# Latent-attention scores split into row-packed content and rotary products, in one attention encoder layer

## The edit

The content features of two heads lie on the two halves of the rows, and the rotary features of four heads on the four quarters, with the rotary key repeated four times. A score is now the sum of two products in one bank: a content product on 64 rows and a rotary product on 32 rows. Two content products stand next to each other, as do four rotary ones, and four banks hold scores (SM), of which even pairs begin with the content products and odd pairs with the rotary ones. The weights of the two up-projections are reordered on the host in their columns. Keys turn in one group of four blocks a tile, queries in one of four and one of two. The query turns of tiles 2 and 3 move into latent steps 1 and 2, and the side turns of the neighbourhood queries, keys and sums of squares move among later steps. The latent output has one bank (OM) and is read in two halves; nav has one bank. Cut to its core (`-` before, `+` after):

```diff
-        kT = at(48, H, SEQ, parts=QK)
-        qT = at(93, H, SEQ, parts=QK)
+        kTn, kTr = at(48, H // 2, SEQ), at(107, SEQ)
+        qTn, qTr = at(93, H // 2, SEQ), at(101, H // 4, SEQ)
...
-        q_sb = at(124, T, H, QK)
-        k_sb = at(80, T, H, QK)
+        q_sb = at(124, T, H * QK)
+        k_sb = at(80, T, H * NOPE)
+        k_rep = at(88, T, 4, ROPE)
...
+        SM = [bank[2], bank[3], bank[4], bank[6]]
         SB = [bank[2], bank[3]]
         RB = [bank[5], bank[4], bank[4], bank[2]]
         OB = [bank[4], bank[5]]
+        OM = bank[5]
...
-        SIDE_A = {9: ("nak", 0, 0), 10: ("nak", 2, 0), 11: ("naq", 0, 0), 13: ("naq", 2, 0)}
-        SIDE_B = {4: ("ms", 0, 0), 8: ("ms", 0, 1), 9: ("nak", 1, 0), 10: ("nak", 3, 0), 11: ("naq", 1, 0),
-                  12: ("ms", 0, 2), 13: ("naq", 3, 0)}
+        SIDE_A = {1: ("q", 2, 0), 2: ("q", 3, 0), 9: ("naq", 0, 0), 10: ("naq", 2, 0), 12: ("nak", 0, 0), 13: ("nak", 2, 0)}
+        SIDE_B = {1: ("q", 2, 1), 2: ("q", 3, 1), 5: ("ms", 0, 0), 9: ("ms", 0, 1), 10: ("naq", 1, 0), 11: ("naq", 3, 0),
+                  12: ("nak", 1, 0), 13: ("ms", 0, 2), 14: ("nak", 3, 0)}
...
-        order += [(w, t, b) for t in range(T) for w in ("k", "q") for b in range(2)]
+        order += [("kr", 0, 0), ("k", 0, 0), ("q", 0, 0), ("q", 0, 1), ("k", 1, 0), ("k", 2, 0), ("q", 1, 0), ("q", 1, 1),
+                  ("k", 3, 0)]
...
-            return bank[2 + i % 4] if i < NAV else bank[6 + i % 2]
+            return bank[2 + i % 4] if i < NAV else bank[7]
+
+        def mixed(half, t, part=1):
+
+            return 2 * T + t + 1 if half else 2 * t + part + 1
...
+            def rope_keys_turned():
+                p = turn["kr", 0, 0]
+                act.wait_ge(s_tp, p + 1)
+                nc.scalar.copy(kTr, TPB[p % 2][:, :]).then_inc(s_tpa[p % 2], 1)
+
+            def keys_turned(t):
+                p = turn["k", t, 0]
+                act.wait_ge(s_tp, p + 1)
+                nc.scalar.activation(kTn[:, :, t * P:(t + 1) * P], TPB[p % 2][:, :].rearrange("p (a b) -> p a b", a=4),
+                                     ACT.Copy, scale=cols[:, C_KG:C_KG + 1]).then_inc(s_tpa[p % 2], 1)
+
+            def queries_turned(t, b):
+                p = turn["q", t, b]
+                act.wait_ge(s_tp, p + 1)
+                if b == 0:
+                    last = nc.scalar.activation(qTn[:, :, t * P:(t + 1) * P],
+                                                TPB[p % 2][:, :].rearrange("p (a b) -> p a b", a=4), ACT.Copy,
+                                                scale=cols[:, C_QG:C_QG + 1])
+                else:
+                    last = nc.scalar.activation(qTr[:, :, t * P:(t + 1) * P],
+                                                TPB[p % 2][:, 0:2 * P].rearrange("p (a b) -> p a b", a=2), ACT.Copy,
+                                                scale=QK ** -0.5)
+                last.then_inc(s_tpa[p % 2], 1)
 
             def na_turned(name, t):
                 dst, col = (nakT, C_NK) if name == "nak" else (naqT, C_NQ)
...
+            def out_squares(t, part):
+
+                act.wait_ge(s_oe, mixed(0, t, part))
+                if part == 0:
+                    act.wait_ge(s_osum, t)
+                nc.scalar.activation(osq[0][:, 2 * part:2 * part + 2, :],
+                                     OM[:, 2 * part * P:2 * (part + 1) * P].rearrange("p (a b) -> p a b", a=2), ACT.Square,
+                                     scale=NAW ** -0.5).then_inc(s_osq, 1)
...
                 s = e - 1
+                if s % 4 == 2:
+                    out_squares(s // 4, 0)
                 if s % 4 == 0 and s > 0:
-                    out_squares(0, s // 4 - 1)
+                    out_squares(s // 4 - 1, 1)
+                if s % 4 == 3 and s > 0:
+                    projection("nav", s // 4, nav, NAW)
                 exps(2 * e)
-                if s == 9:
+                if s == 12:
                     act.wait_ge(s_bm, 1)
                 if s in SIDE_A:
-                    na_turned(*SIDE_A[s][:2])
+                    side_turned(SIDE_A[s])
                 exps(2 * e + 1)
                 for u in (2 * e, 2 * e + 1):
                     scaled(u, Pb[u % 2])
-                if s in SIDE_B and SIDE_B[s][0] in BY_ACT:
-                    na_turned(*SIDE_B[s][:2])
-                if s % 4 == 0 and s > 0:
-                    projection("nav", s // 4 - 1, nav, NAW)
+                if s in SIDE_B:
+                    side_turned(SIDE_B[s])
             projection("nav", T - 1, nav, NAW)
 
...
+            nc.vector.tensor_copy(k_rep, kpr.unsqueeze(2).to_broadcast([P, T, 4, ROPE])).then_inc(s_krep, 1)
...
+            def mix_out(t, part):
 
                 for parity in range(2):
-                    dve.wait_ge(s_pv[parity], (MU * half + (t + 1) * H) // 2)
-                col = C_OUT + 4 * half
-                nc.vector.tensor_tensor(mixTB if half else mixTA[t],
-                                        OB[t % 2][:, :].rearrange("p (a b) -> p a b", a=4),
-                                        cols[:, col:col + 4].unsqueeze(2).to_broadcast([P, 4, P]),
+                    dve.wait_ge(s_pv[parity], 4 * t + 2 * part + 2)
+                col = C_OUT + 2 * part
...
+                if s % 4 == 2:
+                    mix_out(s // 4, 0)
                 if s % 4 == 0 and s > 0:
-                    mix_out(0, s // 4 - 1)
-                for u in (2 * s, 2 * s + 1):
-                    if s + 1 < PAIRS:
-                        score_max(u + 2)
-                    if u % 2 and s + 1 < PAIRS:
-                        row_scale(u + 1)
-                    probs_out(("p", *divmod(u, H)), u, 4)
-                if s + 1 < PAIRS:
+                    mix_out(s // 4 - 1, 1)
+                more = s + 1 < PAIRS
+                if more and s % 2 == 0:
+                    score_max(2 * s + 2)
+                probs_out(("p", *divmod(2 * s, H)), 2 * s, 4)
+                if more:
+                    score_max(2 * s + 3 - s % 2)
+                    row_scale(2 * s + 2)
+                probs_out(("p", *divmod(2 * s + 1, H)), 2 * s + 1, 4)
+                if more and s % 2:
+                    score_max(2 * s + 3)
+                if more:
                     row_scale(2 * s + 3)
                 if s % 4 == 0 and s > 0:
                     squares_sum(0, s // 4 - 1)
...
+                transposes(("k", t, 0), four(k_sb[:, t, :], 0))
+
+            def query_turns(t, b):
                 pe.wait_ge(s_qr, t + 1)
-                for b in range(2):
-                    transposes(("q", t, b), [q_sb[:, t, 4 * b + j, :] for j in range(4)])
-
+                v = q_sb[:, t, b * H * NOPE:]
+                transposes(("q", t, b), [v[:, j * P:(j + 1) * P] for j in range(2 if b else 4)])
+
+            pe.wait_ge(s_krep, 1)
+            transposes(("kr", 0, 0), [k_rep[:, t].rearrange("p a b -> p (a b)") for t in range(T)])
             for t in range(2, T):
                 projection("nak", t, w_k, NAW, s_win[0])
             key_turns(0)
-            query_turns(0)
             projection("naq", 0, w_q, NAW, s_win[1])
+            query_turns(0, 0)
+            query_turns(0, 1)
+            projection("naq", 1, w_q, NAW, s_win[1])
             key_turns(1)
-            query_turns(1)
-            projection("naq", 1, w_q, NAW, s_win[1])
             key_turns(2)
             projection("naq", 2, w_q, NAW, s_win[1])
-            query_turns(2)
+            query_turns(1, 0)
+            query_turns(1, 1)
+            projection("naq", 3, w_q, NAW, s_win[1])
             key_turns(3)
-            projection("naq", 3, w_q, NAW, s_win[1])
-            query_turns(3)
-
-            def scores(u):
+
+            def nope_scores(u, first):
+
                 t, h = divmod(u, H)
-                if h == 0:
+                r = NOPE * (h % 2)
+                last = nc.tensor.matmul(SM[u % 4][:, :], qTn[r:r + NOPE, h // 2, t * P:(t + 1) * P],
+                                        kTn[r:r + NOPE, h // 2, :], start=first, stop=not first)
+                if not first:
+                    last.then_inc(s_S, 1)
+
+            def rope_scores(u, first):
+
+                t, h = divmod(u, H)
+                r = ROPE * (h % 4)
+                last = nc.tensor.matmul(SM[u % 4][:, :], qTr[r:r + ROPE, h // 4, t * P:(t + 1) * P], kTr[r:r + ROPE, :],
+                                        start=first, stop=not first)
+                if not first:
+                    last.then_inc(s_S, 1)
+
+            def even_pair(u):
+
+                if u % H == 0:
                     for b in range(2):
-                        pe.wait_ge(*bank_read(turn["q", t, b]))
-                if u >= 2:
-                    pe.wait_ge(s_ex, u - 1)
-                nc.tensor.matmul(SB[u % 2][:, :], qT[:, h, t * P:(t + 1) * P], kT[:, h, :],
-                                 start=True, stop=True).then_inc(s_S, 1)
-
-            def accumulator_free(q):
-
-                if q >= 2:
```

(141 more changed lines are left out.)

106 lines of the change are left out of this document (54 added, 52 removed).

## The computation

```python
q = (rms_norm(c_q, g_q_a) @ w_q_b).reshape(B, S, 8, 96)
kv = (rms_norm(c_kv, g_kv_a) @ w_kv_b).reshape(B, S, 8, 64 + 64)
q_nope, q_pe = q[..., :64], q[..., 64:]
k_nope, v = kv[..., :64], kv[..., 64:]
# each of the four is RMS-normed; q_pe and the shared k_pe are rotated
s = (jnp.einsum('bqhd,bkhd->bhqk', qn, k_nope)
     + jnp.einsum('bqhr,bkr->bhqk', qp, k_pe)).astype(jnp.float32)
p = jax.nn.softmax(s, axis=-1).astype(v.dtype)
o = jnp.einsum('bhqk,bkhd->bqhd', p, v)
```

## Where the time went without the edit

| what | value |
|---|---|
| median of the timed runs | 474.94 us |
| the profiled execution: its own time, its span | 471.1 us, 469.4 us |
| PE busy in the span | 437.4 us, 93% |
| stretch 69.0 to 113.5 us (projections and turns): PE, ACT, POOL busy | 42.62, 12.23, 36.39 us of 44.5 |
| stretch 113.5 to 203.0 us (latent steps): PE, DVE, ACT busy | 86.35, 50.13, 51.72 us of 89.5 |
| granted TensorE clock in both stretches | 1.00 |
| DVE row maximum of one unit, L1198 | 692 ns |
| ACT exponential of one unit, L855 | 687 ns |
| idle of PE before L1617 (the sum of squares), to 203 us | 2.1 us in 3 waits, for DVE L1104 |

### Profiler output for the unedited kernel

The page is one execution under the profiler, slowest core; times in us unless marked ns, Lnnn a source line. Parts: engine busy times, 40 slices in busy tenths (PEclk is TensorE's granted clock), DMA queues, the critical chain, the costliest instruction groups (busy, mean ns, idle before and its releaser), DMA issues.

```text
span 469.4 us, 7275 instructions
## 1 busy us (share of the span) xinstructions
PE 437.4 (93%) x2614; PEld 215.3 (46%) x2614; DVE 213.8 (46%) x671; ACT 145.5 (31%) x336; POOL 149.6 (32%) x161
## 2 busy tenths in 40 slices
PE   5999999999999999999999999898999999969982
PEld 2554544445555556555455656573333333323220
DVE  2123555523675544646455575868742222221210
ACT  1221522234554556544334443533000000000000
POOL 1160588879169990000000011203431111100121
PEclk9999999999999999999999999999899999989997
DMA  8999993001600000019901017589899999999642
GB/s 322 376 426 349 403 405 143 1 0 54 243 0 1 1 1 2 0 45 416 407 28 46 2 53 262 200 321 373 299 335 381 405 393 373 377 400 354 222 70 38
DMA packets 27881, 100.09 MB, mean 213 GB/s; under 512 B 3392, under 2 KB 4928, under 8 KB 27456
## 3 DMA queue, kind: packets, MB, share of 16 engines
q1 hardware_dynamic: 22224, 86.74, 47.7%
q0 software_dynamic: 3888, 8.41, 7.5%
q10 hardware_dynamic: 1728, 4.40, 2.4%
HBM read 75.35 MB, written 29.97 MB: 224 GB/s over the span
## 4 chain that ended last, share of the span: by engine, by line
PE 74%; DMA 10%; DVE 8%; issue 3%; ACT 2%; POOL 1%; SPq 0%; POOLq 0%; DVEq 0%; ACTq 0%
PE bank L1475 22%; PE bank L1643 10%; PE bank L1822 9%; PE bank L1459 7%; DMA arena<-in_w_gu 6%; PE bank L1547 6%; PE bank L1565 6%; PE bank L1850 5%; PE bank L1510 4%; DMA arena<-slot_rows 2%; PE bank L1589 2%; PE bank L1653 1%; PE bank L1671 1%; DVE arena L1073 1%; DMA slot_rows<-arena,small 1%
## 5 line engine op out<-in xcount | busy, mean ns | idle before, releaser
L1475 PE MATMUL bank<-arena 128*128 128x512 f32 (+1 forms) x256 | 110.2, 580 | 5.8 <-DVE arena L1001 5.8
L1822 PE MATMUL bank<-arena 128*32 (+1 forms) x704 | 78.2, 594 | 1.1 <-DMA arena<-in_w_gu 1.0
L1475 PEld LDWEIGHTS bank<-arena 128*128 128x128 f32 x256 | 47.9, 193 | 53.3 <-issue 53.2
L1459 PEld LDWEIGHTS bank<-small,arena 128*128 128x128 f32 (+1 forms) x348 | 41.2, 138 | 35.2 <-issue 34.2
L1643 PE MATMUL bank<-arena 128*128 128x512 f32 x112 | 54.1, 605 | 0.6 <-issue 0.6
L1459 PE MATMUL bank<-small,arena 128*128 128x128 f32 (+1 forms) x348 | 49.2, 273 | 2.3 <-ACT arena L777 1.9
L709 POOL DMA_INDIRECT out<-arena x11 | 17.0, 1548 | 102.6 <-issue 59.1
L1850 PE MATMUL bank<-arena 128*32 128x512 f32 (+1 forms) x352 | 43.2, 636 | 3.6 <-DMA arena<-in_w_dn 2.5
L582 POOL TENSOR_SCALAR small<-small 128x1 f32<-128x1 f32 x16 | 3.6, 223 | 129.7 <-DVE small L1112 78.2
L1073 DVE COPY arena<-bank 128x512 f32<-128x512 f32 (+2 forms) x64 | 35.8, 581 | 19.3 <-PE bank L1459 19.3
L1822 PEld LDWEIGHTS bank<-arena 128*32 128x32 f32 x704 | 21.7, 110 | 48.4 <-issue 48.0
(11 more groups left out here) (206 smaller groups left out, 494.3 us busy)
## 6 DMA issues: line engine op xcount, KB each, us to landing
arena<-in_w_gu SPq DMA_DIRECT2D x16, 2048.0 KB, 20.7
arena<-in_w_dn SPq DMA_DIRECT2D x16, 1024.0 KB, 22.6
slot_rows<-arena SPq DMA_DIRECT2D x1, 13364.0 KB, 52.2
arena<-slot_rows ACTq DMA_DIRECT2D x8, 514.0 KB, 7.9
arena<-in_w_out SPq DMA_DIRECT2D x2, 2048.0 KB, 7.9
arena<-in_x_turned SPq DMA_DIRECT2D x4, 512.0 KB, 7.1
arena<-in_x SPq DMA_DIRECT2D x4, 512.0 KB, 13.0
arena<-in_w_in_k SPq DMA_DIRECT2D x1, 2048.0 KB, 14.4
```

The source lines that it names most:

```text
L1459: last = nc.tensor.transpose(TPB[p % 2][0:s.shape[-1], b * P:(b + 1) * P], s, ident)
L1475: last = nc.tensor.matmul(product_bank(i)[:, 0:width], hT[:, t, k, :], w[:, k, :], start=(k == 0), stop=(k == KD - 1))
L1822: last = nc.tensor.matmul(GU[g % 2][BLK * b:BLK * (b + 1), :], xT[g % 2][:, k, BLK * b:BLK * (b + 1)], w, start=(k == 0), stop=(k == KD - 1))
```

## Expected

TensorE was taken to bound the kernel before and after. Turns -4.6 and +1.3, VectorE's chain +1.0, squares -2.1 and nav bank +0.7 sum to -3.7 us, giving 471.2 us, 80% range 466.5 to 476.0.

## Measured

Change in run time: -1.1%.

The changed kernel takes 469.07 us, the median of 4 runs (468.41 to 469.97), against 474.44 us for the kernel before in the same comparison (472.79 to 476.03): a ratio of 0.9892, 95% interval 0.9864 to 0.9919, or 5.4 us less.

The account below looks back on a forecast made before the run.

Parts of the forecast that it names:

- Packed scores win nothing: Latent steps: three packed groups at about 1.25 us, 3.75 us per two steps, against 3.8 us before; almost nothing won.
- Turns: Stage before the first score: fewer blocks and shorter waits take 4.6 us off; 1.3 us goes back into the latent steps.
- The wait for the last key copy: Before the first scores: they would wait about 0.9 us for the last key copy.
- VectorE's chain: Even latent steps: two maxima and two copies end some 0.3 us after TensorE; 1.0 us added in all.
- The way to the other side: Latent steps: VectorE sets every step, 11.4 us for two; waits for squares stay; about 477.1 us; slower given 0.13.
- Squares: Latent steps: sums of squares placed a step later remove most of 2.1 us of waits; counted as -2.1 us.
- The nav bank: Latent steps: having a single bank for nav adds about 0.7 us.

## Afterwards

### Why the prediction was right, and where it was not

**The outcome.** The forecast was 471.2 us, a gain of 3.7 us, with a range of 466.5 to 476.0 us; measured were 469.07 us against 474.44 us. Direction and range held. Below, "turns" is the stage of projections and turns up to the first score product, "latent" the steps from there to the first neighbourhood pair. The gain was 5.4 us by the times and 6.55 us in the two stages that the change touches (68.02 to 63.29 us of projections and turns, 97.30 to 95.48 us of latent steps). The forecast sum was too small, by 2.9 us against the stages; that the time missed by 2.1 us only is in part chance, as the last paragraph of this section shows.

**The main cause.** It is the place of the sums of squares and the shorter turning, and the packed score products are in neither. Three steps lead from the kernel before to the changed one. First, the sums of squares were moved a step later: with that alone, the kernel before went from 97.30 to 94.50 us of latent steps and took 471.80 us, 0.49% less (0.31 to 0.67%). Second, the layout leaves 44 blocks to turn instead of 64, 20 blocks at 0.11 us or 2.2 us: the changed kernel with its key and query turns in their old places took 65.90 us in the stage of turns against 68.02 us, and 94.57 us of latent steps. Third, the query turns of tiles 2 and 3 moved into the latent steps and the others spread: 65.90 to 63.29 us of turns, 94.57 to 95.48 us of latent steps. That is 2.8, 2.1 and 1.7 us. The shares depend on the order in which they are counted. In the old layout the spreading was worth nothing (471.81 us with both changes of order, 2.0 us off one stage and 2.0 us onto the other), so that the new layout with its nav placement holds the other 3.8 us; and with the squares put back alone the changed kernel took 472.83 us, with 4.7 us more of latent steps.

**Packed scores win nothing: right, and shown.** The prediction held that each packed group pays for changes of tile shape what it saves in products. With score products on 96 rows put back into the changed kernel, the latent steps took 94.85 us instead of 95.48, so packing costs 0.6 us. Two steps have four whole scores at 0.86 us or three packed groups at 0.86 us, which saves 0.86 us. But two steps with whole scores pay 0.2 us twice, behind the value products, and two with packed scores pay 0.2 us three times before a packed group and 0.15 us three times behind it (turns of 0.59 instead of 0.44 us), 0.65 us more. On top come, in two plain steps, a wait of 0.17 us for VectorE's last copy, and value products that take 1.09 instead of 1.02 us in both. Together that is 0.1 us lost in two steps, as measured (11.19 against 11.07 us). The Trainium skill says in TensorEngine Tiling (Array Packing), section Key Properties, that changing the tiling mode, and not merely the tile, drains TensorE. The trace agrees: 1.06 us behind another shape against 0.86 us within one, and 1.07 us for rotary products right behind content ones.

**Turns: right, but for a slip in the reading.** Forecast were 4.6 us off the stage and 1.3 us put back in the latent steps. The prediction takes the gap of 2.61 us between two projections "four times over"; the chain before has it three times, and 0.87 us twice, which makes the same 9.6 us. Measured were 4.73 us off. Before, four groups of turns between two projections had two banks, and PE waited for ScalarE; now there are at most two groups, and no wait. Latent steps 1 and 2, which now hold the query turns of tiles 2 and 3, took 6.91 + 5.82 us against 11.19 us for two plain ones, 1.5 us more; against the same kernel without query turns in them, all latent steps together took 0.9 us more, as the turns fill time in which PE would wait for VectorE (0.7 us of waits instead of 1.6). The wait for the last key copy, forecast at 0.9 us, was 1.4 us.

**VectorE's chain: placed in the wrong steps, about the right size.** The prediction looked for 0.3 us of waiting in the even steps. There the value products begin 0.01 us after the last nav chunk. The waits lie in odd steps, where the maximum of the next pair (L1252) stands before the last copy (L1119): the chain after, from the four rotary products (L1617) to the value products (L1653),

```profile
155.98 1.11 PE bank L1617 x6
157.09 0.68 DVE small L1252
...
158.69 0.70 DVE arena L1119
...
159.52 1.09 PE bank L1653 x16
```

ends with the copy (L1119), not with nav. The whole cost of packing, this included, was 0.6 us where 1.0 us was forecast. The way to the other side, VectorE setting every step at 11.4 us for two, did not come about: two took 11.19 us, and every other one had no such wait.

**Squares: mechanism right, undersized.** The prediction counted 2.1 us of waits. In the kernel before, the sum on TensorE (L1617) waits for VectorE to add up the squares (L1104):

```profile
142.78 0.97 DVE arena L1104
...
143.88 0.35 PE bank L1617 x2
```

With the squares alone a step later this is

```profile
148.98 0.12 PE bank L1617 x2
```

so the wait goes and 0.23 us of the sum's own time as well, three times: 2.8 us. In the changed kernel the same move is worth 4.7 us: one nav chunk less (0.86 us) stands before the sum there, and with the squares put back the three waits were 3.9 us.

**The nav bank: the step that failed.** The prediction gave the single nav bank 0.7 us of waits. None is in the trace: the nav products (L1538) have no idle time before them in the latent steps. It overlooked what moving the chunks does: the pair of chunks that stood in the last latent step, before the turns, where it delayed them by its whole length, now stands in the first, where PE waited for VectorE. The chain before, from the first nav chunks (L1475) to the first values (L1565), which wait for a copy by VectorE (L1073), and then the last step from values to values:

```profile
115.56 1.72 PE bank L1475 x4
...
120.24 0.60 DVE arena L1073
120.98 1.09 PE bank L1565 x16
...
205.19 1.02 PE bank L1565 x16
206.22 1.91 PE bank L1475 x4
...
210.04 1.09 PE bank L1565 x16
```

And after, the same two places, with nav products at L1538, values at L1653 and a turn (L1522) right behind the values of the last step but one:

```profile
117.31 0.86 PE bank L1538 x2
...
118.18 1.09 PE bank L1653 x16
...
201.55 1.02 PE bank L1653 x16
202.58 0.60 PE bank L1522 x4
...
204.64 1.09 PE bank L1653 x16
```

The first score to the first values went from 7.14 to 7.93 us (8.00 with whole scores), values to values in the last step from 4.85 to 3.09 us: 0.9 to 1.0 us less where 0.7 us more was forecast. This is argued from the rows; it was not run alone. It makes up more than half of the 2.9 us between the forecast sum and the stages, and the undersized squares 0.7 us.

**What stays open.** The stages gained 6.55 us and the medians 5.4 us; the interval of the ratio, 0.8 to 1.4%, is 3.8 to 6.5 us. In the two profiled executions the part before the first up-projection product took 45.82 us before and 46.96 us after, and the part from the first neighbourhood pair to the end 258.3 and 261.2 us. Neither need be the work of the change. The first varied from 45.84 to 47.16 us over the other kernels, and was 45.84 us in the changed kernel with whole scores, which is the same up to there. As for the last part, the profiled execution of the kernel before is 3.3 us under its median, and its 258.3 us are the shortest of all eight kernels: the other seven took 260.2 to 261.5 us, with the squares alone moved 260.2 us and with them put back 261.5 us. Inside it, the writes of rows (DMA slot_rows) took 4.61 and 8.30 us at the chain's last such piece, PE waited 1.1 and 5.6 us for gathered rows, and the granted clock in the 25 us around this wait was 1.00 before (345 to 370 us) and 0.86 after (339.6 to 364.6 us). But the same piece took 8.44 us with the squares alone moved and 5.21 us with the turns together, and no run isolates it. Which part of the remaining 1.2 us is chance is not shown.

### What to carry to other kernels

Before small products are packed on row groups, count the changes of tile shape that the packing brings between its neighbours: here 0.86 us saved in two steps met 0.65 us of such changes and a new wait, and the layout paid because it had 20 fewer blocks to turn (2.1 us) and so let the turns be spread without a wait between projections. Look for small reductions that TensorE consumes in the step in which VectorE makes them; a step later each cost 0.1 to 0.2 us instead of 1.0. Where a loop of filler work has a step that waits and one that does not, move the filler from the latter to the former, and count it in the sum. What a move is worth depends on what else stands in the step: the same one was worth 2.8 us in one layout and 4.7 us in the other.

### What the runs showed of the hardware

A change between two packed shapes costs as much as one between a packed and a whole one: rotary products on row quarters took 1.07 us right behind content products on row halves, and 1.07 us behind a turn. Four products on row quarters (eight instructions) took as long as one whole product of the same 512 columns and its change of shape, 1.07 against 1.06 us, so the four did run side by side.
